# Three units first, the fourth behind, at the five changes of stage of a two-block network kernel

**Profiler page.** One profiled execution on the slowest core, in us unless ns is written; L12 is line 12 of the kernel. 1 busy time (PEld: TensorE's weight loads), 2 busy tenths in 40 slices (PEclk: granted clock), 3 DMA queues, 4 the chain that ended last, 5 costly groups with the idle time before them and its releaser, 6 DMA issues.

```text
span 2679.0 us, 36867 instructions
## 1 busy us (share of the span) xinstructions
PE 2559.1 (96%) x13456; PEld 2081.0 (78%) x13456; DVE 1217.1 (45%) x2007; ACT 1061.5 (40%) x1658; POOL 972.0 (36%) x431
## 2 busy tenths in 40 slices
PE   4999989999999999999999998999899999999998
PEld 2777768877888866669888887788668888988887
DVE  6777766576545746655111127554112111531122
ACT  3466644322225246654222235713342223442232
POOL 1333334455554210013444443302214445344443
PEclk9999999999999999999999999999999999999999
DMA  6433334577653200011333331201103333133231
GB/s 256 154 107 117 103 126 142 173 234 230 215 185 121 99 24 25 17 40 60 99 99 105 94 100 58 78 10 40 55 16 95 108 112 111 63 95 101 94 110 55
DMA packets 74994, 276.55 MB, mean 103 GB/s; under 512 B 8144, under 2 KB 10576, under 8 KB 73456
## 3 DMA queue, kind: packets, MB, share of 16 engines
q1 hardware_dynamic: 56672, 201.66, 23.8%
q10 hardware_dynamic: 18192, 73.08, 7.9%
HBM read 272.54 MB, written 2.16 MB: 103 GB/s over the span
## 4 chain that ended last, share of the span: by engine, by line
PE 84%; DVE 7%; DMA 4%; issue 3%; ACT 2%; DVEq 0%; SPq 0%; POOL 0%; ACTq 0%; POOLq 0%
PE G L293 28%; PE STAT_G L293 27%; DMA mod_w<-in_modw 3%; PE B L306 2%; DVE mod_w L347 2%; PE B L580 2%; PE B L293 2%; PE B L1314 2%; PE NRM L1351 1%; PE B L2336 1%; PE B L2022 1%; DMA const<-in_const 1%; PE STAT_G L1332 1%; PE STAT_G L306 1%; PE G L306 1%
## 5 line engine op out<-in xcount | busy, mean ns | idle before, releaser
L278 POOL TENSOR_TENSOR w_lo<-raw,w_hi 128x1024 fp32r<-128x1024 f32 x375 | 933.1, 2499 | 1655.6 <-ACT w_hi L270 1650.8
L270 ACT ACTIVATE w_hi<-raw 128x1024 fp32r<-128x1024 f32 x375 | 386.7, 1052 | 311.9 <-PE STAT_G L293 127.8
L293 PE MATMUL G<-h_hi,w_hi 128*128 128x512 f32 x888 | 352.2, 397 | 1.0 <-DVE tn L978 0.8
L293 PE MATMUL STAT_G<-h_hi,w_hi 128*128 128x512 f32 x872 | 346.5, 397 | 6.4 <-POOL w_lo L278 2.0
L293 PE MATMUL G<-h_lo,w_hi 128*128 128x512 f32 x888 | 346.0, 390 | 0.0
L293 PE MATMUL G<-h_hi,w_lo 128*128 128x512 f32 x888 | 345.8, 389 | 0.0
L293 PE MATMUL STAT_G<-h_lo,w_hi 128*128 128x512 f32 x872 | 340.4, 390 | 0.0
L293 PE MATMUL STAT_G<-h_hi,w_lo 128*128 128x512 f32 x872 | 340.4, 390 | 0.0
L347 DVE SCALAR_TENSOR_TENSOR mod_w<-mod_w,const 128x1024 f32<-128x1024 f32 x96 | 189.8, 1993 | 65.4 <-DMA mod_w<-in_modw 65.3
L293 PEld LDWEIGHTS G<-h_hi,w_hi 128*128 128x128 f32 x888 | 166.9, 188 | 41.4 <-issue 7.4
L293 PEld LDWEIGHTS STAT_G<-h_hi,w_hi 128*128 128x128 f32 x872 | 164.4, 189 | 43.9 <-issue 7.1
(11 more groups left out here) (553 smaller groups left out, 4408.6 us busy)
## 6 DMA issues: line engine op xcount, KB each, us to landing
raw<-in_units SPq DMA_DIRECT2D x375, 512.0 KB, 3.6
mod_w<-in_modw ACTq DMA_DIRECT2D x96, 512.0 KB, 4.7
mod_first<-in_modw ACTq DMA_DIRECT2D x8, 1024.0 KB, 20.2
acsb<-acs ACTq DMA_DIRECT2D x16, 512.0 KB, 3.6
cw<-in_cw ACTq DMA_DIRECT2D x2, 2048.0 KB, 8.7
x<-in_x SPq DMA_DIRECT2D x1, 2048.0 KB, 26.8
out<-x SPq DMA_DIRECT2D x1, 1024.0 KB, 4.8
out<-x SPq DMA_DIRECT2D x2, 512.0 KB, 3.1
```

Source lines behind the costliest of these rows:

```text
L270: act.activation(w_hi[s][:, :], raw[s][:, :], ACT.Identity).then_inc(hi_done, 1)
L278: pool.tensor_tensor(w_lo[s][:, :], raw[s][:, :], w_hi[s][:, :].bitcast(F32), ALU.subtract).then_inc(lo_done, 1)
L293: ins = pe.matmul(out[0:m, :], a[s][:, k * P:k * P + m], b[:, c], start=(n == 0 and q == 0), stop=(n == len(blocks) - 1 and q == 2))
```

**Timings so far.**

| | us |
|---|---|
| median of 3 runs | 2679.03 |
| lowest, highest | 2676.23, 2679.85 |
| the profiled execution's own time | 2680.78 |
| its span, first to last instruction | 2679.0 |
| mean granted TensorE clock, share of full | 0.988 |

**Task.**

```python
def rmsnorm(x, g):
    xf = x.astype(jnp.float32)
    y = xf * lax.rsqrt(jnp.mean(xf * xf, axis=-1, keepdims=True) + EPS)
    return (y * g.astype(jnp.float32)).astype(x.dtype)

def adaln(x, g, shift, scale):
    return rmsnorm(x, g) * (1 + scale[:, None, :]) + shift[:, None, :]
...
        x = x + g_m[:, None, :] * rmsnorm(y, norm_post_mix[i])
        h = adaln(x, norm_pre_ffn[i], sh_f, sc_f)
        x = x + g_f[:, None, :] * rmsnorm(swiglu(h, ffn_w_in[i], ffn_w_out[i]), norm_post_ffn[i])
```

**Modification.** Two edits, both in code that all five changes of stage share. In `late_next` PE waits for three units' `w_lo` instead of four, and for the tiles 0, 1 and 2 of half 0 it works the blocks of three units only. At tile 3 it waits for the fourth unit and works that unit's blocks of the tiles 0 to 3 together; from tile 4 on all four run together as before. In `late_scalar` ACT makes the first root ahead of `prep` of the fourth unit instead of behind it.

```diff
-            pe.wait_ge(lo_done, u + 4)
+            pe.wait_ge(lo_done, u + 3)
             for k in range(KC):
                 pe.wait_ge(hl_done, k0 + k + 1)
-                for e in range(4):
+                for e in range(3):
                     block(e, k, 0)
+                if k == 3:
+                    pe.wait_ge(lo_done, u + 4)
+                for i in range(0 if k == 3 else k, k + 1 if k >= 3 else k):
+                    block(3, i, 0)
                 if 2 <= k < 6:
                     pre_sums(pe, name, 1, range(2 * k - 4, 2 * k - 2))
...
             late_square(act, name, 7, 1, y0)
+            late_root(act, pre, 0, h0 + PRE_A + 7, NRM, (ys_done, 16 * p + KC))
             prep(act, u1 + 11)
-            late_root(act, pre, 0, h0 + PRE_A + 7, NRM, (ys_done, 16 * p + KC))
             late_root(act, name + "_b", 1, h0 + POST_B, B6)
             for i in range(KC):
                 late_high(act, k0, i, 0, bcol)
```

**After the run.** The kernel needs nearly the same time, 0.25% more.

| | before | after |
|---|---|---|
| median of 20 runs each, us | 2679.59 | 2685.91 |
| ratio to before, 95% interval | | 1.0025, 1.0018 to 1.0032 |
| span of the profiled execution, us | 2679.0 | 2688.0 |

The change costs 0.25%, 6.7 us by the ratio. The forecast was +5.75 us, 2684.8, with "slower by over 0.2%" at 0.60.

The account below looks back on a forecast made before the run. The prediction took PE, busy for 96% of the span, to bound the kernel. It added 2.8, 2.34 and 0.61 us, 5.75 in all, to 2679.03, forecasting 2684.8 us, range 2681.0 to 2688.5.

Parts of the forecast that it names:

- Which wait comes last: Before PE's first L580 matmul, DVE's `h_lo` ends last; the fourth unit's `w_lo` is ready in time, so relaxing it gains 0.
- Part 1: ACT's earlier root delays POOL's `w_lo`, which holds DVE's first `h_lo`; PE starts 0.56 us later at five places, 2.8 us.
- Part 2: Three units at tiles 0 to 2 leave PE idle: 0.78 us a place at full clock, 0 at half, 2.34 us.
- The clock: Behind the stage changes, half clock at three of five starts instead of two, costing 0.61 us.
- The sum: Over all five stage changes, the three costs 2.8, 2.34 and 0.61 make 5.75 us slower.
- Rival A: ACT's earlier first root reaches `h_lo`, PE starts 0.89 us sooner at each change: -3.4 us, 2675.6 us; chance 0.05.

Follow-up runs that it names:

- the pair of kernels without half clock: PE's three-unit order added to the kernel with both edits together, beside that kernel itself: 2674.25 us against 2670.99 us.
- tile 0 in PSUM: Changed kernel with x times the first root of its first tile written to the fourth unit's PSUM bank instead of SBUF: 2679.49 us, ratio 1.0006.
- both edits together: Kernel before with fourth unit's `w_hi` ahead of half 1's last square and first `h_hi` ahead of the second root: 2670.99 us, ratio 0.9974.
- the last kernel above: Changed kernel with first tile's root product in PSUM and first `h_hi` ahead of the second root: 2673.94 us, ratio 0.9978.

**Why the prediction was right.**

*Which wait comes last.* Right: `h_lo`, not `w_lo`. PE's order alone left 2.02 us, and `w_hi` earlier alone changed nothing, although the source view puts 12 us to POOL.

*Part 1.* Forecast 2.8 us, measured 3.06 of idle time in the changed kernel and 3.01 with ACT's order alone (2.8 with half 0, which was 0.25 shorter there). The mechanism is the forecast one: `h_hi` in its place to 0.01 us, `h_lo` 1.06 us long (1.04 was written), ending 0.28 us behind POOL. At post_ffn0 and post_ffn1 it was 0.66 us, the bound that was given for the places' differences. Reading it in one place and multiplying by five was the small error.

*Part 2.* Forecast 0.78 us a place at full clock and 0 at half clock, measured 0.71 (post_mix0, post_mix1; 0.70 to 0.73 in the pair of kernels without half clock), and -0.07 and +0.01 (post_ffn0, post_mix2). The second tile started 1.40 us behind the first instead of 1.5: `h_lo` came in steps of 1.49 us as before (457.14, 458.63), but PE followed the second by 0.06 us and not by 0.15. Over the four places whose clock was as before, the term measured 1.36 against 1.56.

*The clock.* The count was right, three of five, by luck: its working was not. I had put the one more down to the longer idle time and the two pauses. The kernels here give 5 of 10 starts at half clock behind 2.6 to 2.7 us idle (the change, and ACT's order alone) and 10 of 20 behind 2.0 us (before, PE's order alone, tile 0 in PSUM, `w_hi` earlier alone): the same share. The timed runs neither show nor exclude one more: their mean granted clock is 0.9853 in the changed kernel (20 runs) and 0.9857 before (85), and one stretch of 3.4 us is 0.0006. And the size of the term was off. At post_ffn1, PE's order at full clock is 15.68 us, and at half clock here 16.77, so the stretch cost 1.09 us and not 0.61. It was taken to begin 0.3 us behind the start; it began at 1623.6, 1.8 us behind it, and so covered less of PE's waiting and more of its work:

```profile
1623.18 0.31 PE L580 MATMUL G<-h_hi,w_hi 128*36 128x256 f32 x1 [0.17 <-DVE h_lo L747]
...
1623.75 0.42 PE L580 MATMUL STAT_G<-h_lo,w_hi 128*128 128x256 f32 x1
...
1626.74 1.16 PE L568 MATMUL B<-sq,const 128*128 128x256 f32 x4
```

These are the second tile (full pace), the first matmul at the slow pace, and the first pair of sums, 4.96 us behind the start.

*The sum.* 3.06 + 1.36 + 1.81 at post_ffn1, where 0.78 + 0.61 was forecast, is 6.2 us, against 5.75. Of it 1.09 is the clock at post_ffn1, which the next execution may not have. The 6.7 us of the timed runs, with 4.8 to 8.6 as their interval, agree with both sums and can't tell them apart; what stands firm are the two terms, 3.06 and 0.71 a place at full clock.

*Rival A* put -3.4 us on a first root that carries through. The kernel that makes it so came to -3.2 in the trace, with the half-clock stretches gone as A had them, and to -5.9 us (-3.5 to -8.3) by the ratio. That the trace meets A's sum is in part luck: at post_mix0 the idle time fell by 1.25 us, where A had 0.89, and half 0 grew by 1.15, where A had 0.78. The change itself did nothing of it, since `h_hi` did not move.

**What to carry to other kernels.**

Before moving an instruction earlier, follow its result to the next wait of each engine on the way: the first root was 0.9 us early and no one could use it, while what it was moved past, the weights of one unit, was 0.9 us late and met another engine's work. A wait that a view names may not be the one that ends last; the two ends beside the start tell. Where an engine has a list in fixed order and is the bound, giving it less to do at the start than it could do costs what it idles. It could pay if the start itself came earlier by more, which no kernel here showed: the start gained 0.2 to 0.3 us over the best order of four units, and half 0 lost 0.8 to 1.0.

**What the runs showed of the hardware.**

**A VectorE instruction with two inputs in SBUF waits for the end of a GpSimd instruction that it meets.** Of 256 columns it ends 0.28 us behind it, whether GpSimd's had 0.25 us left when it began (both edits together) or 0.86 (the changed kernel at post_ffn0), so part of its own 0.48 us passes in the wait. With one of the two inputs in PSUM it takes its 0.48 us in the midst of GpSimd's, with 2.1 us of that still to run in the last kernel above. The Trainium skill says in "SBUF — State Buffer", section "Who interferes with whom", that DVE contends with a GpSimd instruction that reads SBUF when it has two inputs in SBUF, and not with one. These traces agree, and one operand's place was worth 3.2 us of PE's idle time over the five places.

**The clock and idle time.** Over the eleven profiled kernels with five changes of stage each, of 30 starts behind 1.99 to 2.68 us idle 15 ran into a stretch at 0.5, which began between 0.3 us ahead of the start and 1.9 us behind it, lasted 3.4 us, and cost about 1.4 us of PE's time in the order of four units (1.41 by half 0 at post_mix2, 16.46 us before and 15.05 with `h_hi` ahead). Of 25 starts behind 0.77 to 1.77 us, none had. The timed runs say the same: their mean granted clock is 0.9848 to 0.9858 in each of the six kernels with the longer idle time and 0.9876 to 0.9882 in each of the five with the shorter. So with 0.3 us less idle time at each place came a second gain larger than the first, which the expectation had allowed for but not counted on. That the idle time is the cause is argued and not shown: all five of these kernels also have the first `h_hi` ahead of the second root, and no run shortens the idle time in another way. Why one start behind 2.02 us loses the clock and the next doesn't, no run here shows.
